# Expert weights from two single-pass products per token, one-hots made for four tokens at once, key lookup partly on GpSimd

**Trace summary.** How to read it: one execution, slowest core, us unless ns; L and a number is a source line. 1 busy time by engine, 2 the same in 40 slices (tenths; PEclk the granted TensorE clock), 3 DMA queues, 4 the chain that set the end, 5 groups by cost and what they waited for, 6 DMA issues and landing times.

```text
span 1685.3 us, 27871 instructions
## 1 busy us (share of the span) xinstructions
PE 1622.6 (96%) x10342; PEld 1399.5 (83%) x10342; DVE 1082.2 (64%) x1928; ACT 683.4 (41%) x972; POOL 32.5 (2%) x80
## 2 busy tenths in 40 slices
PE   7999898999999999999899999999999999999997
PEld 6676567789999456678899999999999888888885
DVE  6992221346543536736549999898884777777776
ACT  4225112244432233222344565554555444444442
POOL 2002000000000000100000000000000000000000
PEclk9999899999999999999999999999999999999999
DMA  6352934435555222031428887755556777777773
GB/s 259 124 197 100 397 110 179 168 119 186 190 176 170 74 75 100 1 111 40 175 88 230 221 230 225 216 162 160 152 162 209 230 231 230 232 232 232 233 232 109
DMA packets 92382, 293.56 MB, mean 174 GB/s; under 512 B 10256, under 2 KB 43152, under 8 KB 77584
## 3 DMA queue, kind: packets, MB, share of 16 engines
q1 hardware_dynamic: 92160, 292.21, 54.1%
q10 hardware_dynamic: 144, 0.26, 0.0%
HBM read 274.60 MB, written 17.83 MB: 174 GB/s over the span
## 4 chain that ended last, share of the span: by engine, by line
PE 89%; DVE 6%; DMA 3%; ACT 1%; issue 1%; SPq 0%; DVEq 0%; ACTq 0%
PE ps L380 89%; DMA ring<-in_w_mod 1%; DVE big L1254 1%; DVE split_ring L1744 1%; DVE big L1163 1%; DMA ring<-in_peer_u 1%; DVE x L1879 0%; DMA kept_acts<-acts 0%; DVE big L1793 0%; DVE big L1797 0%; DVE big L1795 0%; DVE hh L1464 0%; DMA ring<-in_peer_v 0%; DMA x<-in_x 0%; DVE big L1652 0%
## 5 line engine op out<-in xcount | busy, mean ns | idle before, releaser
L380 PE MATMUL ps<-split_hh,split_ring 128*128 128x256 f32 x3072 | 378.2, 284 | 2.6 <-DVE split_ring L1744 2.3
L380 PEld LDWEIGHTS ps<-split_hh,split_ring 128*128 128x128 f32 x3072 | 370.9, 192 | 3.9 <-DVE split_ring L1744 1.7
L380 PE MATMUL ps<-split_ring 128*128 128x512 f32 (+1 forms) x2048 | 362.5, 340 | 2.6 <-DVE split_ring L1744 2.6
L380 PEld LDWEIGHTS ps<-split_ring 128*128 128x128 f32 x2048 | 313.8, 188 | 51.2 <-DVE split_ring L1744 3.3
L1744 DVE TENSOR_TENSOR split_ring<-ring,split_ring 128x1024 fp32r<-128x1024 f32 x256 | 312.0, 1221 | 48.8 <-ACT split_ring L2239 46.8
L380 PE MATMUL ps<-hh,ring 128*128 128x256 f32 (+1 forms) x816 | 206.8, 414 | 7.9 <-DVE hh L1186 4.3
L2246 ACT ACTIVATE split_ring<-ring 128x1024 fp32r<-128x1024 f32 x128 | 135.9, 1062 | 185.1 <-DMA ring<-in_peer_v 185.1
L380 PEld LDWEIGHTS ps<-hh,ring 128*128 128x128 f32 x816 | 156.1, 192 | 57.2 <-issue 37.7
L2239 ACT ACTIVATE split_ring<-ring 128x1024 fp32r<-128x1024 f32 x128 | 135.3, 1057 | 76.6 <-DMA ring<-in_peer_u 76.4
L380 PE MATMUL ps<-split_ffn_h,split_ffn_w 128*128 128x256 f32 x1056 | 130.3, 287 | 3.5 <-ACT split_ffn_h L2100 3.5
L380 PEld LDWEIGHTS ps<-split_ffn_h,split_ffn_w 128*128 128x128 f32 x1056 | 129.2, 194 | 4.6 <-issue 3.9
(11 more groups left out here) (296 smaller groups left out, 1615.9 us busy)
## 6 DMA issues: line engine op xcount, KB each, us to landing
ring<-in_peer_u SPq DMA_DIRECT2D x128, 512.0 KB, 4.0
ring<-in_peer_v SPq DMA_DIRECT2D x128, 512.0 KB, 3.7
ring<-in_w_mod SPq DMA_DIRECT2D x24, 1024.0 KB, 5.1
ring<-in_ffn_in SPq DMA_DIRECT2D x22, 1024.0 KB, 4.9
ring<-kept_acts SPq DMA_DIRECT2D x128, 128.0 KB, 3.4
ring<-in_ffn_out SPq DMA_DIRECT2D x11, 1024.0 KB, 4.9
ring<-in_w_out SPq DMA_DIRECT2D x8, 1024.0 KB, 9.3
ring<-in_peer_wq SPq DMA_DIRECT2D x8, 1024.0 KB, 5.9
```

Source lines behind the costliest of these rows:

```text
L380: return nc.tensor.matmul(out, lhsT, rhs, start=start, stop=stop, skip_group_check=True)
```

**Old kernel.**

| of the profiled execution | |
|---|---|
| time of this execution | 1686.99 us |
| its span in the profile | 1685.3 us |
| granted TensorE clock, mean | 0.985 of full |
| TensorE busy (products) | 1622.6 us, 96% |
| VectorE busy | 1082.2 us, 64% |
| ScalarE busy | 683.4 us, 41% |
| GpSimd busy | 32.5 us, 2% |
| chain that ended last | PE 89%, DVE 6%, DMA 3%, ACT 1% |

**Computes.**

```python
def peer_ffn(h, wq, keys, u_tab, v_tab):          # per block of 128 tokens, d = 1024
    q = (xb @ wq).reshape(128, 8, 2, 128)
    s = scores of both halves of q against 128 keys each
    top_s, top_i = lax.top_k(s, 16)               # best 16 keys of each half
    cand = the 16 x 16 sums of the two halves
    best_s, best_c = lax.top_k(cand, 16)          # best 16 pairs
    i1 = jnp.take_along_axis(top_i[:, :, 0], best_c // 16, axis=-1)
    i2 = jnp.take_along_axis(top_i[:, :, 1], best_c % 16, axis=-1)
    idx = i1 * 128 + i2
    ...                                           # softmax over the 16 gives the weight of each
    # the output sums weight * gelu(h . u[idx]) * v[idx] over the 128 chosen experts
```

**Change tried.** Before, VectorE made the weighted one-hot of each token with an instruction of its own (compare, then multiply), and a plain one-hot for four tokens at once; TensorE multiplied the two in full fp32. Now VectorE makes three tiles for four tokens each: the plain one-hot of the first key, that of the second, and the first times the rounded weight. GpSimd makes a fourth, the first one-hot times the remainder of the weight. TensorE makes two single-pass products for each token and adds them in its accumulator. Two buffers take the place of four. GpSimd also makes three of the four multiplications of 128 x 2048 elements in the lookup of keys. The groups are spread over chunks 68 to 124 in place of 76 to 120, so 1.75 chunks follow each two groups, where it was 1.375.

```diff
-EXP_AT, KEYS_AT, G_AT, U_AT = (32, 72), 60, 76, 120
+EXP_AT, KEYS_AT, G_AT, U_AT = (32, 64), 56, 68, 124
+HITS = (0, 1), (0, 0), (1, 1)
...
-        hot = [half_slots[:, n, :].rearrange("p (n s e) -> p n s e", n=4, s=2) for n in (10, 11, 4, 5)]
+        hot = [split["ring"][:, s, :].rearrange("p (i n e) -> p i n e", i=4, n=4) for s in (5, 2)]
+        hot_rows = [ring[:, s, 3 * 4 * NE:].rearrange("p (n e) -> p n e", n=4) for s in (5, 2)]
+        keys_high, keys_rest = split["idx"][:, 2, :], (first_rest, ident)
...
             def expert_weights(n, half, first_=False):
-                pe.wait_ge(hot_ready, n + 1)
                 if not first_:
                     pe.wait_ge(w_read, n - 1)
-                for q in range(4):
-                    last = mm(ps[:, 2 + half, q * NE:(q + 1) * NE], hot[n % 4][:, q, 0, :], hot[n % 4][:, q, 1, :])
+                for part, ready in ((1, hot_ready), (2, flag("rest_hot_ready"))):
+                    pe.wait_ge(ready, n + 1)
+                    for q in range(4):
+                        last = mm(ps[:, 2 + half, q * NE:(q + 1) * NE], hot[n % 2][:, part, q, :], hot[n % 2][:, 0, q, :],
+                                  part == 1 and q == 0, part == 2)
                 last.then_inc(w_made, 1)
...
+            def ids_of(b, i):
+                s.wait("hits_ready", HITS.index((b, i)) + 1)
+                v.tensor_reduce(keys3[:, i, b], hits[i], AX.X, ALU.add)
...
-                for i in range(2):
-                    link(v.tensor_tensor(hit, side_f[:, i, b].unsqueeze(3).broadcast_to(four), sixteen, ALU.is_equal))
-                    next_u()
-                    link(v.tensor_tensor(hit, hit, tf[:, b, :, i, :].unsqueeze(2).broadcast_to(four), ALU.mult))
-                    next_u()
-                    link(v.tensor_reduce(keys3[:, i, b], hit, AX.X, ALU.add))
-                    next_u(2)
+                same(1).then_inc(flag("hits_begun"), 1)
+                next_u()
+                last = same(0)
+                if b == 0:
+                    last.then_inc(flag("hits_begun"), 1)
+                    next_u()
+                else:
...
             def one_hot(n):
-                if n >= 4:
-                    dve.wait_ge(w_made, n - 3)
-                for q in range(4):
-                    at = 4 * n + q
-                    v.tensor_scalar(hot[n % 4][:, q, 0, :], iota, idx[:, 0, at:at + 1], idx[:, 2, at:at + 1],
-                                    ALU.is_equal, ALU.mult)
-                last = v.tensor_tensor(hot[n % 4][:, :, 1, :], iota.unsqueeze(1).broadcast_to([P, 4, NE]),
-                                       idx[:, 1, 4 * n:4 * n + 4].unsqueeze(2).broadcast_to([P, 4, NE]), ALU.is_equal)
-                last.then_inc(hot_ready, 1)
+                at = slice(4 * n, 4 * n + 4)
+                places = iota.unsqueeze(1).broadcast_to([P, 4, NE])
+                spread = lambda t: t.unsqueeze(2).broadcast_to([P, 4, NE])
+                if n >= 2:
+                    s.wait("rest_hot_ready", n - 1)
+                v.tensor_tensor(hot_rows[n % 2], places, spread(idx[:, 0, at]), ALU.is_equal).then_inc(flag("rows_ready"), 1)
+                if n >= 2:
+                    dve.wait_ge(w_made, n - 1)
+                v.tensor_tensor(hot[n % 2][:, 0], places, spread(idx[:, 1, at]), ALU.is_equal)
+                s.wait("rows_ready", n + 1)
+                v.tensor_tensor(hot[n % 2][:, 1], hot_rows[n % 2], spread(keys_high[:, at].bitcast(F32)), ALU.mult).then_inc(hot_ready, 1)
...
+            for n, (b, i) in enumerate(HITS):                     # GpSimd
+                s.wait("hits_begun", n + 1)
+                g.tensor_tensor(hits[i], hits[i], tf[:, b, :, i, :].unsqueeze(2).broadcast_to(four), ALU.mult)\
+                    .then_inc(flag("hits_ready"), 1)
+            for n in range(T // 4):
+                s.wait("rows_ready", n + 1)
...
+                if n >= 2:
+                    pool.wait_ge(flag("expert_weights_made"), n - 1)
+                at = 4 * n % P
+                g.tensor_tensor(hot[n % 2][:, 2], hot_rows[n % 2],
+                                keys_rest[4 * n // P][:, at:at + 4].unsqueeze(2).broadcast_to([P, 4, NE]), ALU.mult)\
+                    .then_inc(flag("rest_hot_ready"), 1)
```

More of the change, by code:

```diff
@@ L127, in program @@
         acts = [par[:, 0:T], sb("acts", [P, T])]
+        first_rest = sb("first_rest", [P, P])
         kept_acts = nc.dram_tensor("kept_acts", (NE, P, T), F32, kind="Internal").ap()
@@ L274, in program @@
         bsum = area.take(TB, PH)
+        hits = [hit, area.take(PH, TOPK, TOPK)]
         g_all = big.rearrange("p (t e) -> p t e", e=NE)
         half_slots = ring.rearrange("p s (n w) -> p (s n) w", n=2)
-        hot = [half_slots[:, n, :].rearrange("p (n s e) -> p n s e", n=4, s=2) for n in (10, 11, 4, 5)]
+        hot = [split["ring"][:, s, :].rearrange("p (i n e) -> p i n e", i=4, n=4) for s in (5, 2)]
+        hot_rows = [ring[:, s, 3 * 4 * NE:].rearrange("p (n e) -> p n e", n=4) for s in (5, 2)]
+        keys_high, keys_rest = split["idx"][:, 2, :], (first_rest, ident)
         u_tile, v_tile = half_slots[:, 0:4, :], half_slots[:, 4:8, :]
@@ L982, in turn_keys @@
                 pe.wait_ge(flag("picked"), b + 1)
-                plan.add(("keys3", b), ("act",), banked=False)
+                plan.add(("keys3", b), ("act", "dve"), banked=False)
                 plan.bank["keys3", b] = 4 + b
@@ L1764, in _ @@
             four = [P, PH, TOPK, TOPK]
+            sixteen = iota[:, 0:TOPK].unsqueeze(1).unsqueeze(1).broadcast_to(four)
+            def ids_of(b, i):
+                s.wait("hits_ready", HITS.index((b, i)) + 1)
+                v.tensor_reduce(keys3[:, i, b], hits[i], AX.X, ALU.add)
             def best_of_sides(b):
                 for j in range(2 * PH):
+                    if b == 1 and j in (6, 12):
+                        ids_of(0, 2 - j // 6)
+                        next_u()
                     s.after(("psc", b, j // 4), "act")
@@ L1790, in best_of_pairs @@
                 link(last)
-                sixteen = iota[:, 0:TOPK].unsqueeze(1).unsqueeze(1).broadcast_to(four)
-                for i in range(2):
-                    link(v.tensor_tensor(hit, side_f[:, i, b].unsqueeze(3).broadcast_to(four), sixteen, ALU.is_equal))
+                same = lambda i: v.tensor_tensor(hits[i], side_f[:, i, b].unsqueeze(3).broadcast_to(four), sixteen, ALU.is_equal)
+                same(1).then_inc(flag("hits_begun"), 1)
[3 more added lines that the diff above has]
+                    last.then_inc(flag("hits_begun"), 1)
                     next_u()
-                    link(v.tensor_tensor(hit, hit, tf[:, b, :, i, :].unsqueeze(2).broadcast_to(four), ALU.mult))
-                    next_u()
-                    link(v.tensor_reduce(keys3[:, i, b], hit, AX.X, ALU.add))
+                else:
+                    link(last)
                     next_u(2)
+                    link(v.tensor_tensor(hit, hit, tf[:, b, :, 0, :].unsqueeze(2).broadcast_to(four), ALU.mult))
+                    next_u(G_AT - u_at[0])
+                    v.tensor_reduce(keys3[:, 0, b], hit, AX.X, ALU.add)
+                    ids_of(1, 1)
             def pick(b):
@@ L1813, in _ @@
             best_of_pairs(1)
-            next_u(G_AT - u_at[0])
+            assert u_at[0] == G_AT, u_at
             pick(1)
@@ L1821, in one_hot, with weights_rest @@
             def one_hot(n):
-                if n >= 4:
-                    dve.wait_ge(w_made, n - 3)
-                for q in range(4):
-                    at = 4 * n + q
-                    v.tensor_scalar(hot[n % 4][:, q, 0, :], iota, idx[:, 0, at:at + 1], idx[:, 2, at:at + 1],
-                                    ALU.is_equal, ALU.mult)
-                last = v.tensor_tensor(hot[n % 4][:, :, 1, :], iota.unsqueeze(1).broadcast_to([P, 4, NE]),
-                                       idx[:, 1, 4 * n:4 * n + 4].unsqueeze(2).broadcast_to([P, 4, NE]), ALU.is_equal)
-                last.then_inc(hot_ready, 1)
-            s.after(("keys3", 0), "act")
+                at = slice(4 * n, 4 * n + 4)
[9 more added lines that the diff above has]
+                v.tensor_tensor(hot[n % 2][:, 1], hot_rows[n % 2], spread(keys_high[:, at].bitcast(F32)), ALU.mult).then_inc(hot_ready, 1)
+            def weights_rest(b):
+                bank = s.product(("keys3", b))
+                s.after(("keys3", b), "act")
+                s.took(("keys3", b), v.tensor_tensor(keys_rest[b], bank[:, 2 * P:3 * P], keys_high[:, b * P:(b + 1) * P].bitcast(F32),
+                                                     ALU.subtract))
+            weights_rest(0)
             for g in range(T // 8):
                 if g == T // 16:
-                    s.after(("keys3", 1), "act")
+                    weights_rest(1)
                 for half in range(2):
@@ L2276, in keep_keys @@
             def keep_keys(b):
```

(13 more changed lines are left out.)

**After the run.** The changed kernel takes 1720.07 us (median of 4 runs, 1713.61 to 1721.8), the kernel before 1686.29 us beside it: a ratio of 1.02, with a 95% interval of 1.0163 to 1.0237. The change costs 34 us.

The account below looks back on a forecast made before the run. TensorE bounded the first pass before; afterwards VectorE, taking turns with GpSimd, needs 7.7 us a step. So 32 steps and 4 chunks last 258 us against 241, 17 us slower: 1702 us, range 1655 to 1724.

Parts of the forecast that it names:

- VectorE and GpSimd take turns: First pass, one-hots: the two engines hold each other up, so VectorE's step of 6.3 us grows towards 8 us.
- a step of two groups and 1.75 chunks grows to 7.7 us: First pass, groups: VectorE's step, taken as 7.7 us since records overlap; 32 steps and 4 chunks last 258 us.
- 1.1 was estimated: Groups: a two-input GpSimd instruction of 512 elements was put at 1.1 us, 2.2 us in a step.
- The step before: First pass before the change: two groups and 1.375 chunks on TensorE were put at 6.0 us.
- 17 were forecast: Chunks and groups of the first pass: 258 us after the change against 241 us before, 17 us slower.
- a product in one pass takes half of an fp32 record's time: Expert products on TensorE: each about half of the fp32 record's 122 ns, so a group costs 0.5 us.
- 64 groups cost TensorE 28 us less: First pass, expert products: cheaper single-pass products save TensorE 28 us, all on the path if one-hots come in time.
- the way to 1659 us: First pass: engines run side by side, TensorE stays the bound, 28 us come through; faster by over 0.5% had chance 0.41.
- the forecast's step: Two groups and 1.75 chunks after the change, without hold-ups: TensorE 1.06 + 5.2 = 6.3 us, VectorE also 6.3 us.
- the lookup's part on GpSimd is a relief of 2 to 3 us: Key lookup: its own relief was put at 2 to 3 us, inside the error of the forecast.

Follow-up runs that it names:

- the kernel with the new products alone: Kernel before with its own lookup and schedule; only the products changed, VectorE's keys read from PSUM, remainder tile by GpSimd: 1685.46 us, ratio 0.9994.

**Why the prediction was right in direction and too small.**

The forecast was 1702 us, 16 us slower; measured was 34 us slower.

The main cause: GpSimd and VectorE hold each other up. In the groups, VectorE's multiplication of 128x512 was held until GpSimd's ended and took 1.52 us; with GpSimd silent, or with VectorE's keys read from PSUM, it took 0.68 us. At the lookups a VectorE compare took 6.7 us for 2.3. With all of GpSimd's work in the first pass given to VectorE, the kernel took 1700.5 us, so the help costs 20 of the 34 us. The other 14 us came with the schedule and the order of the lookup: groups from chunk 68 and not 76, and the last reductions with no chunk beside them; how they divide between the two was not run. Step by step, with the lookup's multiplications back on VectorE the kernel took 1713.4 us, with VectorE's keys read from PSUM besides 1699.5 us, and with the old schedule and lookup put back as well 1685.5 us, a ratio of 0.9994 (0.998 to 1.0009) to the kernel before. Nothing was on the other side of the ledger: the new products are no cheaper than the old.

- That VectorE and GpSimd take turns: right. The Trainium skill, "SBUF — State Buffer", section "Who interferes with whom", says that a VectorE instruction with two SBUF inputs contends with a GpSimd instruction that reads SBUF, that one with at most one SBUF input outside the two-port modes does not, and that the port pair the two share is "an exclusive lock". The traces agree: 1.52 us against 0.68 for VectorE, 1.42 against 1.04 for GpSimd, and 0.29 us unchanged for VectorE's one-input searches.
- That a step of two groups and 1.75 chunks grows to 7.7 us: nearly. It took 7.4 us. GpSimd's instruction takes 1.04 us by itself (1.1 was estimated), but each lengthened VectorE's multiplication by only 1.52 - 0.68 = 0.84 us. The step before was also put too high, at 6.0 us from busy times whose records overlap at their ends; it took 165.04 / 40 x 1.375 = 5.67 us. In the groups behind chunk 68 the loss was 12 us, with two groups fewer to make there, where 17 were forecast.
- That a product in one pass takes half of an fp32 record's time, so that 64 groups cost TensorE 28 us less: wrong, and with it the way to 1659 us. (The 28 us go with 0.53 us a group, which the forecast's step uses; with the 0.5 us that it names they would be 31.) Sixteen products take 1.90 us, sixteen fp32 records 1.95. Streaming 64 columns and not 128 left it at 1.87 us; loading 64 columns of weights made it 1.12. The 256 fp32 products stood in the trace as 512 records with 512 weight loads, and the 512 single-pass products are 512 of each as well. The number of loads did not fall, and here that sets the time. The Trainium skill, "TensorE: Matmul & The Clock Gate", section "LDWEIGHTS (loading the stationary operand)", gives P / 1.2 ns for P columns of weights; by it an estimate is 107 ns for 128 and 53 for 64. The traces agree for 128 and lie a little above for 64: less the length of one record, (1.90 - 0.28) / 15 is 108 ns a product, and (1.12 - 0.22) / 15 is 60 ns.
- The step of the prediction that made it too small: that the lookup's part on GpSimd is a relief of 2 to 3 us "inside the error". Ahead of chunk 68 the first pass lost 20.6 us. TensorE's waits there, from 870 to 1100 us, came to 14.2 us where they were 2.3: 4.3 and 4.2 us stand at the two lookups, 2.0 and 1.5 before the first two groups. These two groups, now made there, are 3.1 us of products. The rest, some 5.6 us, is within what the lower clock behind the waits can cost (an estimate from the granted clock of three windows: at most 8.6 us). With the lookup's multiplications given back to VectorE alone, the kernel took 6.7 us less, though the intervals overlap. The step was mis-sized because a GpSimd instruction of 128x2048, 5.5 us long, was not costed as a hold-up, as that of 128x512 was, and because eight chunks fewer to cover VectorE's search for the keys, and what comes last before the first group, were not looked at.

**What to carry to other kernels.**

Before work goes to GpSimd, look at what VectorE does at that time: where both read two tensors from SBUF one waits for the other (1.52 us for 0.68 here), and a VectorE operand read from PSUM took the conflict away. Before products are split into cheaper passes, count the weight loads: for products of 128 x 128 weights and 128 columns the load set the pace here, and a split that kept their number saved nothing. And when work moves ahead of a hand-over, count the chunks that are left to cover it.

**What the runs showed of the hardware that was not expected.**

- A long hole in TensorE's work cost more than its length. After the 4.30 us wait for the lookup the next 24 products took 4.63 us, where 24 without a hole before them took 3.09 in the kernel with the new products alone. The granted clock is 0.91 in that window of 20 us, and 0.83 in the two from 1060 to 1100 us, which hold waits of 4.2, 2.0 and 1.5 us: means of stretches at 2.4 GHz and at 1.2. In the kernel before, without such waits, it is 1.00 in all three.
- VectorE paid nothing for reading its small operand from PSUM: 0.678 us in place of 0.678 for a compare of 128x512 (means of 64).
